# Weight splits in front of the head norms, and the sliding queries' norm behind all projections

## The diff under test

On VectorE, norms 1 and 2 move behind one or several splits of weights. The sliding keys' norm becomes number 3 (one row of 256, bank 5 and squares 6), and the sliding queries' norm number 4 (two rows, bank 4 and squares 0 and 1). The latter is applied behind the last projection's split, in front of the first maximum of scores. On ScalarE the squares of both move behind the copy of the sliding values, and their roots move accordingly. The first scores wait for three norms, no longer for all; the sliding scores wait for the fifth. The gate products (line 683) keep their wait for the fourth root.

```diff
--- before.py
+++ after.py
@@ -668,10 +668,10 @@
             cmp_turn(0)
             cmp_hidden_of(1, 0)
             cmp_out_of(0)
-            head_norm(3, 2)
+            head_norm(3, 1)
             project(8, slot_rows)
             cmp_hidden_of(1, 1)
-            head_norm(4, 1)
+            head_norm(4, 2)
             T.wait_ge(*cmp_out.at(2 * l + 1))
             T.matmul(misc[0][:, 1, 0:N_CMP], c("blk"), k_root, start=True, stop=True).then_inc(*kc_mean.next())
 
@@ -722,7 +722,7 @@
                 else:
                     T.wait_ge(*kc_normed.at(l + 1))
                     T.wait_ge(*cmp_copied.at(2 * l + 2))
-                    T.wait_ge(*head_normed.at(5 * l + 5))
+                    T.wait_ge(*head_normed.at(5 * l + 3))
                 for b in range(2):
                     k, out = proj[pr, 2, b, :], bank[2 + b]
                     T.matmul(out[:, LATE], q[:, P:S], k, start=True, stop=True)
@@ -740,6 +740,7 @@
                     T.wait_ge(*probT_made2.at(8 * l + h))
                 else:
                     T.wait_ge(*gate_ready.at(l + 1))
+                    T.wait_ge(*head_root.at(5 * l + 5))
                 for b in range(2):
                     causal_turn(bank[4 + b], lg[:, b, :])
                 T.transpose(bank[6][0:N_CMP0, 0:P], lg[:, 0, CE], c("ident"))
@@ -784,6 +785,7 @@
 
             head = 12 * L + 8
             T.wait_ge(*y_made.at(16 + 12 * l + 8))
+            T.wait_ge(*head_normed.at(5 * l + 5))
 
             def swa_scores(h):
                 g, t = h // 2, h % 2
@@ -1230,30 +1232,30 @@
             ahead(at("wq"))
             head_norm(1, 2)
             ahead(at("k1"))
-            squares(3, proj[:, 6, :, :], mix_out.at(7 * l + 7))
             cmp_hidden_of(0)
-            head_norm(2, 2)
             ahead(at("wkv"))
             AC.wait_ge(*mix_read7.at(l + 1))
             for rt in range(ST):
                 i = AC.activation(proj[:, 7, 1, rt * P:(rt + 1) * P], dense[1][:, 1, rt * P:(rt + 1) * P], ACT.Copy,
                                   scale=scale_col[:, rt:rt + 1])
             i.then_inc(*mix_rows.next())
-            squares(4, proj[:, 7, 0:1, :], mix_read7.at(l + 1))
+            squares(3, proj[:, 7, 0:1, :], mix_read7.at(l + 1))
+            squares(4, proj[:, 6, :, :], mix_out.at(7 * l + 7))
             cmp_turn(0)
             ahead(at("v0"))
+            ahead(at("nv"))
             cmp_out_of(0)
-            head_norm(3, 2)
-            ahead(at("nv"))
+            head_norm(2, 2)
             out_rows(8, "nv")
             ahead(at("v1"))
             cmp_hidden_of(1)
-            head_norm(4, 1)
+            head_norm(3, 1)
             AC.wait_ge(*kc_mean.at(l + 1))
             AC.activation(k_root, misc[0][:, 1, 0:N_CMP], ACT.Sqrt, bias=eps).then_inc(*kc_root.next())
             AC.wait_ge(*gate_made.at(l + 1))
             AC.activation(gates_T, bank[5][0:24, 0:S], ACT.Copy).then_inc(*gate_copied.next())
             cmp_turn(1)
+            head_norm(4, 2)
             ahead(at("sv"))
             AC.wait_ge(*gate_turned.at(l + 1))
             for rt in range(2):
@@ -1820,18 +1822,17 @@
             ahead(at("k0"))
             cmp_blocks(1)
             ahead(at("wq"))
-            head_norm(1, proj[:, 1, :, :], small_2("nsa_q"))
             out_T(6, "wq")
             ahead(at("k1"))
-            head_norm(2, proj[:, 2, :, :], small_2("nsa_k"))
+            head_norm(1, proj[:, 1, :, :], small_2("nsa_q"))
             ahead(at("wkv"))
             V.wait_ge(*slot_end(at("wkv")))
             V.tensor_tensor(proj[:, 7, 0, :], dense[1][:, 0, :], scale, ALU.mult).then_inc(*mix_read7.next())
             ahead(at("v0"))
-            head_norm(3, proj[:, 6, :, :], small_2("swa_q"))
             ahead(at("nv"))
+            head_norm(2, proj[:, 2, :, :], small_2("nsa_k"))
             ahead(at("v1"))
-            head_norm(4, proj[:, 7, 0:1, :], small_2("swa_k"))
+            head_norm(3, proj[:, 7, 0:1, :], small_2("swa_k"))
             V.wait_ge(*kc_root.at(l + 1))
             V.reciprocal(k_root, k_root).then_inc(*own.next())
             V.wait_ge(*own.last())
@@ -1881,6 +1882,7 @@
                 m.then_inc(*probs_made.next())
 
             slots = iter(range(12))
+            head_norm(4, proj[:, 6, :, :], small_2("swa_q"))
             nsa_max(0)
             V.wait_ge(*gate_ready.at(l + 1))
             for n in range(1, 8 + 2):
```

## The program it belongs to

```python
h = rms_norm_2(x, mix_norm[l])
nq, nkc, nvc, nks, nvs, nkw, nvw, ngate, sq, sk, sv, wq, wk, wv, bgate = split(h @ w_in[l])
# compressed, selected and window attention: 8 heads of 64, 2 key groups
qg = rms_norm_2(nq, q_norm)              # head norms 0 and 1
kc = rms_norm_2(silu(blocks(nkc) @ cmp_k_w1) @ cmp_k_w2, k_norm)
vc = silu(blocks(nvc) @ cmp_v_w1) @ cmp_v_w2
ks, kw = rms_norm_2(nks, k_norm), rms_norm_2(nkw, k_norm)   # head norm 2
gates = sigmoid(ngate)
# stick breaking attention on sq, sk, sv: 4 heads, no norm
# sliding attention of window 128 with sinks: 4 query heads, 2 key heads
qs = rms_norm_2(wq, swa_q_norm)          # sliding queries
kp = rms_norm_2(wk, swa_k_norm)          # sliding keys
merged = g0 * (y_nsa @ w_up_nsa) + g1 * (y_sb @ w_up_sb) + g2 * (y_swa @ w_up_swa)
x = x + merged @ w_out[l]
```

## Where the time went without the edit

| | before |
|---|---|
| time, median of 3 runs | 2268.0 us (2252.72 to 2273.11) |
| the profiled execution's own time | 2268.34 us |
| its span | 2267.0 us |
| mean granted clock of TensorE | 0.988 |
| TensorE matmuls | 2171.6 us, 96% of the span |
| VectorE | 1403.9 us, 62% |
| ScalarE | 1128.0 us, 50% |
| HBM | 159 GB/s over the span |

### Its profile

The page is one execution under the profiler, slowest core; times in us unless marked ns, Lnnn a source line. Parts: engine busy times, 40 slices in busy tenths (PEclk is TensorE's granted clock), DMA queues, the critical chain, the costliest instruction groups (busy, mean ns, idle before and its releaser), DMA issues.

```text
span 2267.0 us, 41174 instructions
## 1 busy us (share of the span) xinstructions
PE 2171.6 (96%) x17546; PEld 2074.3 (91%) x17546; DVE 1403.9 (62%) x2152; ACT 1128.0 (50%) x1757; POOL 72.8 (3%) x80
## 2 busy tenths in 40 slices
PE   7979999999989999999999999999999999999999
PEld 6868899989869899999998888999999998889999
DVE  5755666655646566566567667766666576677664
ACT  4554454444634544444445656545444466555442
POOL 4100000000000000000000000000000000000000
PEclk9989999999989999999999999999999999999999
DMA  5433246646414255655555334566555554235554
GB/s 214 151 110 112 93 151 213 219 134 204 131 57 149 80 187 186 201 161 187 186 177 177 112 94 131 192 192 195 188 189 190 183 168 131 94 115 183 187 194 141
DMA packets 98486, 360.34 MB, mean 159 GB/s; under 512 B 11136, under 2 KB 11149, under 8 KB 97920
## 3 DMA queue, kind: packets, MB, share of 16 engines
q1 hardware_dynamic: 96192, 349.22, 47.4%
q0 software_dynamic: 1680, 5.35, 0.8%
q10 hardware_dynamic: 432, 3.15, 0.4%
HBM read 356.61 MB, written 3.43 MB: 159 GB/s over the span
## 4 chain that ended last, share of the span: by engine, by line
PE 81%; DVE 12%; ACT 5%; issue 1%; DMA 0%; ACTq 0%; DVEq 0%; SPq 0%
PE bank L296 70%; DVE w_lo L1407 3%; PE bank L382 2%; ACT w_hi L883 1%; DVE rinv L1794 1%; PE bank L387 1%; PE bank L319 1%; PE bank L383 1%; PE bank L728 1%; DVE xn_lo L1429 1%; DVE x L1469 1%; DVE sq L1465 1%; DVE sq L1981 1%; PE bank L378 0%; DMA raw<-in_stream 0%
## 5 line engine op out<-in xcount | busy, mean ns | idle before, releaser
L1407 DVE TENSOR_TENSOR w_lo<-raw,w_hi 128x1024 fp32r<-128x1024 f32 x664 | 794.8, 1233 | 391.6 <-ACT w_hi L883 390.9
L296 PE MATMUL bank<-xn_hi,w_hi 128*128 128x256 f32 x3168 | 896.4, 283 | 36.6 <-DVE xn_lo L1429 28.0
L296 PE MATMUL bank<-xn_lo,w_hi 128*128 128x256 f32 x3168 | 885.8, 280 | 0.0
L296 PE MATMUL bank<-xn_hi,w_lo 128*128 128x256 f32 x3168 | 885.7, 280 | 0.0
L883 ACT ACTIVATE w_hi<-raw 128x1024 fp32r<-128x1024 f32 x664 | 672.8, 1050 | 246.9 <-PE bank L296 238.6
L296 PEld LDWEIGHTS bank<-xn_hi,w_hi 128*128 128x128 f32 x3168 | 600.4, 190 | 48.4 <-issue 41.1
L296 PEld LDWEIGHTS bank<-xn_hi,w_lo 128*128 128x128 f32 x3168 | 600.2, 189 | 0.0
L296 PEld LDWEIGHTS bank<-xn_lo,w_hi 128*128 128x128 f32 x3168 | 597.7, 189 | 1.3 <-issue 1.0
L296 PE MATMUL bank<-hid_hi,w_hi 128*128 128x256 f32 x1056 | 295.0, 279 | 0.0
L296 PE MATMUL bank<-hid_lo,w_hi 128*128 128x256 f32 x1056 | 295.0, 279 | 0.0
L296 PE MATMUL bank<-hid_hi,w_lo 128*128 128x256 f32 x1056 | 295.0, 279 | 0.0
(11 more groups left out here) (354 smaller groups left out, 2762.9 us busy)
## 6 DMA issues: line engine op xcount, KB each, us to landing
raw<-in_stream SPq DMA_DIRECT2D x664, 512.0 KB, 4.2
skew<-vec POOLq DMA_DIRECT2D x12, 192.0 KB, 4.3
table<-skew POOLq DMA_DIRECT2D x1, 1408.0 KB, 7.3
con<-in_con ACTq DMA_DIRECT2D x1, 1029.0 KB, 15.1
x<-in_x ACTq DMA_DIRECT2D x1, 1024.0 KB, 6.9
xn<-in_mem ACTq DMA_DIRECT2D x1, 1024.0 KB, 11.3
out<-x SPq DMA_DIRECT2D x4, 256.0 KB, 3.6
logit<-in_small POOLq DMA_DIRECT2D x3, 288.5 KB, 3.1
```

Source lines behind the costliest of these rows:

```text
L296: m = T.matmul(out, a, b, start=first and j == 0, stop=True, skip_group_check=True)
L1407: V.tensor_tensor(w_lo[m % RING], raw[m % RING], w_hi[m % RING].bitcast(F32), ALU.subtract).then_inc(*lo_done.next())
```

## Measured

The kernel now needs 0.55% more time.

The changed kernel took 2272.69 us (median of 20 runs, 2261.86 to 2300.37) against 2262.74 us for the kernel before on the same chip (20 runs, 2247.56 to 2287.9). The ratio is 1.0055, with an interval of 1.0032 to 1.0077: slower by 0.0055 x 2262.74 = 12.4 us, at least 7.2 and at most 17.4. The ratio and its interval are taken over the fast runs alone, without those that were over 1.5% longer than the fastest, and so they differ a little from the medians, which lie 9.95 us apart. The prediction was 2273 us, as 5 us above 2268.0: the side was right, and the size was less than half of what the chip showed.

A forecast was written before the change was run, and what follows sets the result against it. TensorE was taken as nearly always busy, losing only short waits. Waits won and added came to about 2.5 us slower per layer, 5 us over two layers above 2268.0: 2273 us, range 2260 to 2282.

The forecast's parts named there:

- Splits in time: Splits before norms on VectorE: weights for wkv and nv come in time, TensorE ends nv about 1.8 us earlier.
- The remark that TensorE has no wait on VectorE to win further back: Further back in the layer, the heads' loop was said to hold no TensorE wait on VectorE to win.
- The gate products wait for the keys' root: On TensorE, gate products wait 2.2 us longer for the sliding keys' root and begin about 0.4 us later.
- The queries' norm in front of the maximum: Sliding queries' norm, 4.1 us on VectorE, delays first scores' maximum 2.5 us; TensorE's 1.4 us wait grows about the same.
- The sum: Whole kernel: about 2.5 us per layer, the 0.4 included; over two layers 5 us slower, 0.2%.
- The other side: Keys' root and maximum early enough to be hidden: 1.8 to 2.4 us won per layer, about 2264 us; no separate chance.

## Afterwards

### Why the prediction had the side right and the size too small

**The main cause.** The change makes TensorE wait longer at two places in each layer, 2.63 us, new, for the sliding keys' root ahead of the gate products, and 3.35 in place of 1.41 us ahead of the second stick-breaking scores, and behind both waits its granted clock falls. That outweighs the 2.4 us that the earlier splits win. With both waits undone (the gate products written to another bank, the first maximum of scores taken ahead of the sliding queries' norm on VectorE), and the rest of the change left as it is, the kernel took 2259.33 us, 0.9966 of the kernel before (0.9938 to 0.9995), where the change as it stands is at 1.0055 (1.0032 to 1.0077).

**Splits in time, 1.8 us earlier at the end of nv: right, a little small.** The waits for the low half of split weights fell from 2.9 to 1.0 us per layer; the copy of nv began 2.0 us earlier, and the product ahead of the gates 2.4. The remark that TensorE has no wait on VectorE to win further back did no harm but was not exact: in the second layer such waits of 0.97, 1.53 and 0.93 us stood there before, and 0.96, 1.72 and 0.93 us after.

**The gate products wait for the keys' root: right.** They were forecast 0.4 us later than before and came 0.3 us later. ScalarE's chain behind the copy of nv lasted 6.2 us, as in the kernel before: a split of 2.01 us, the Silu, the root, and two loads of function tables of 1.28 us each. The Trainium skill, ScalarE: Activation LUTs, section "Table sets: the hidden batching unit", advises to batch functions by set, which this order breaks, and puts a load at about 2.7 us; here each took 1.28 us, and that is what counts in the chain. With the gate products moved to another bank the wait was gone.

**The queries' norm in front of the maximum: right in kind, too small for the maximum, and near for the wait partly by luck.** The maximum was expected 2.5 us later, and the wait to grow by as much. Counted from the layer's first head norm, the maximum came 4.0 us later (58.7 in place of 54.8), since the gate products ended 2.0 us later and ScalarE's copy of the gates, its next root and its split stand behind them. The wait grew by only 1.9, from 1.41 to 3.35, because TensorE too came to it 2.0 us later. With the clock kept up by products in the waits, the maximum came 2.0 to 2.2 us later, near the forecast. With the maximum put ahead of that norm the wait was 1.41 again.

**The sum: wrong, for a term that was not in it.** The prediction added waits alone, 2.5 us per layer, and put the work behind them at its old length. The waits did come to about that: 0.3 net at the gate products and 1.9 behind them, 2.2 us. The layer lost 6.9. The rest, about 4.6 us, is work at a lower clock: the 16 gate products took 5.30 us in place of 3.63, 1.7 more, and the 8 us behind the second wait had a granted clock of 0.50 and 0.78, so 4 x 0.50 + 4 x 0.22 = 2.9 us lost. Each wait was taken as the time between two products, and the rate behind it as given. The kernel before invited that, since its wait of 1.41 us was followed by a clock of 1.00 in both layers.

When TensorE was given products on ones for the length of both waits, the gate products began within 0.3 us of where they had, but the clock behind both waits stayed at 1.00, the gate products were back at 379 ns each, and the layers took 145.0 and 143.2 us in place of 148.2 and 148.3. The time, 1.0032 (1.0002 to 1.0062), is too wide to tell this from the changed kernel. By an estimate from the last two, (1 - clock) x span, the change loses 42.5 - 34.1 = 8.4 us of clock; with two layers' waits of 2.0 to 2.2 us that makes 12.4 to 12.8 us, where 12.4 were measured. The Trainium skill, TensorE: Matmul & The Clock Gate, section "What's actually happening", says that the clock of the array has two levels, 1.2 and 2.4 GHz, and that idleness brings the lower one. The trace agrees: 0.50 in 1262 to 1266 us, right behind the wait of 3.35 us, and 1.00 over both filled waits and the products behind them.

**The other side** was named as a case in which root and maximum come early enough to be hidden, with about 2264 us, some 4 us below the kernel before. The kernel with both waits undone is that case: 2259.33 us against 2265.64.

What stays open is when the clock falls. With the second wait alone put back to 1.41 us, it still fell to 0.50 behind it in the first layer, and the layers took 148.1 and 144.8 us. So in one execution the 4.6 us can be laid to the two waits together, not shared out between them. Over the runs, the mean granted clock was 0.9831 with the second wait alone put back and 0.9833 with the first alone undone, each about halfway between 0.9813 and 0.9849. The traced execution of the kernel before had 0.988, above the 0.985 of its runs, so its clock of 1.00 behind the waits of 1.41 us may be a favourable case; no second trace shows it.

### What to carry to other kernels

When two steps change places, follow every wait that counts on their order: a wait for "the fourth root" kept its number here and came to mean another norm, whose root lay behind a Silu and two table loads. A step taken out of one queue must not be put directly in front of something that another engine waits for; the 4.1 us of the norm are hidden behind the maximum and not in front of it. And a new wait of some microseconds on TensorE is to be priced with what follows it: here the lower clock behind the waits cost about twice what the waits added.

### What the runs showed of the hardware

The clock of TensorE fell behind waits of 1.41 us and less, and not every time. In the kernel before, a wait of 1.41 us in each layer left it at 1.00; with the same wait in the kernel whose maximum of scores stands ahead of the sliding queries' norm, and whose TensorE had waited 2.62 us some 17 us earlier, it went to 0.80, 0.50 and 0.85 over 12 us in the first layer. In the kernel before it fell behind a wait of 0.96 us, further back in the first layer, to 0.72 over 1318 to 1322 us, and stayed at 1.00 behind the like wait of 0.97 us in the second. In the kernel with both waits undone, a wait of 1.5 us was followed by 1.00 in the first layer and by two windows of 10 us at 0.91 and 0.92 in the second. So the length of the last wait alone does not tell whether the clock falls.

A fall can also cost nothing. The one over 1318 to 1326 us of the kernel before, 0.72 and 0.86, left its layer at 141.3 us, where the second layer, without it, took 141.4: there TensorE waits 1.53 us for a split weight soon after, and in the layer of the fall it does not.
